# Conformer block on eight cores: order of the accumulating weight transfers in the first feed-forward layer

**Profiler page.** How to read it: one execution, slowest core, us unless ns; L and a number is a source line. 1 busy time by engine, 2 the same in 40 slices (tenths; PEclk the granted TensorE clock), 3 DMA queues, 4 the chain that set the end, 5 groups by cost and what they waited for, 6 DMA issues and landing times.

```text
span 769.9 us, 11248 instructions; the slowest of 8 cores (758.7 to 769.9 us)
## 1 busy us (share of the span) xinstructions
PE 733.4 (95%) x4342; PEld 666.0 (86%) x4342; DVE 596.1 (77%) x836; ACT 410.0 (53%) x573; POOL 48.7 (6%) x63
## 2 busy tenths in 40 slices
PE   8999799989999899989998999999999999999996
PEld 6799699979999799989998899899987777678885
DVE  5957589658957694778666798979939888799996
ACT  4635435553345434444345344563246887687885
POOL 0101001001011100100101000000000000000000
PEclk9999899998999999989999999999999999999999
DMA  8674865767478567766776574597217999999991
GB/s 268 200 137 110 218 161 119 193 155 174 109 181 171 125 157 153 176 153 161 146 154 170 127 240 173 151 280 287 65 36 213 324 321 356 313 329 315 332 336 61
DMA packets 49757, 151.09 MB, mean 196 GB/s; under 512 B 4776, under 2 KB 4904, under 8 KB 49448
## 3 DMA queue, kind: packets, MB, share of 16 engines
q1 hardware_dynamic: 38448, 111.95, 45.6%
q0 software_dynamic: 7920, 28.84, 20.8%
q10 hardware_dynamic: 3336, 9.59, 3.6%
HBM read 149.83 MB, written 3.15 MB: 199 GB/s over the span
## 4 chain that ended last, share of the span: by engine, by line
PE 56%; DMA 20%; DVE 13%; issue 5%; ACT 5%; POOL 0%; SPq 0%; DVEq 0%; ACTq 0%; POOLq 0%
DMA w_raw<-weights 20%; PE ps L791 15%; PE ps L793 15%; PE ps L792 15%; DVE f_lo L1813 7%; ACT f_hi L1355 3%; PE ps L1020 2%; PE ps L847 2%; PE ps L859 2%; DVE x L1978 2%; DVE w_lo L608 1%; PE ps L1276 1%; PE ps L1092 1%; ACT w_hi L1346 1%; PE ps L1160 1%
## 5 line engine op out<-in xcount | busy, mean ns | idle before, releaser
L791 PE MATMUL ps<-s_hi,f_hi 128*128 128x320 f32 x560 | 179.0, 320 | 24.7 <-DVE f_lo L1813 24.7
L1813 DVE TENSOR_TENSOR f_lo<-w_raw,f_hi 128x1024 fp32r<-128x1024 f32 x107 | 127.4, 1219 | 90.2 <-ACT f_hi L1355 90.2
L792 PE MATMUL ps<-s_lo,f_hi 128*128 128x320 f32 x560 | 176.4, 315 | 0.0
L793 PE MATMUL ps<-s_hi,f_lo 128*128 128x320 f32 x560 | 176.3, 315 | 0.0
L1355 ACT ACTIVATE f_hi<-w_raw 128x1024 fp32r<-128x1024 f32 x107 | 108.2, 1052 | 83.6 <-DMA w_raw<-weights 37.3
L791 PEld LDWEIGHTS ps<-s_hi,f_hi 128*128 128x128 f32 x560 | 108.4, 194 | 27.3 <-DVE f_lo L1813 27.1
L792 PEld LDWEIGHTS ps<-s_lo,f_hi 128*128 128x128 f32 x560 | 108.7, 194 | 0.1
L793 PEld LDWEIGHTS ps<-s_hi,f_lo 128*128 128x128 f32 x560 | 108.3, 193 | 0.0
L791 PE MATMUL ps<-d_hi,f_hi 128*128 128x320 f32 x312 | 96.8, 310 | 2.8 <-DVE f_lo L1813 1.8
L608 DVE TENSOR_TENSOR w_lo<-w_raw,w_hi 128x1024 fp32r<-128x1024 f32 x75 | 90.5, 1221 | 7.7 <-ACT w_hi L1346 6.5
L792 PE MATMUL ps<-d_lo,f_hi 128*128 128x320 f32 x312 | 96.4, 309 | 0.0
(11 more groups left out here) (235 smaller groups left out, 1276.7 us busy)
## 6 DMA issues: line engine op xcount, KB each, us to landing
w_raw<-weights SPq DMA_DIRECT2D x152, 512.0 KB, 6.3
w_raw<-weights POOLq DMA_DIRECT2D x55, 512.0 KB, 8.1
w_wide<-weights SPq DMA_DIRECT2D x54, 512.0 KB, 10.8
x<-x_in SPq DMA_DIRECT2D x8, 320.0 KB, 8.6
bias_rows<-rel_ext ACTq DMA_DIRECT2D x4, 640.0 KB
bias<-bias_rows ACTq DMA_DIRECT2D x8, 320.0 KB, 8.0
gates<-b_gate ACTq DMA_DIRECT2D x1, 1536.0 KB, 10.3
w_raw<-weights SPq DMA_DIRECT2D x4, 256.0 KB, 8.2
```

The lines of the kernel that those rows point to most:

```text
L791: nc.tensor.matmul(dst, sh, mh, start=start, stop=False, skip_group_check=chained)
L792: nc.tensor.matmul(dst, sh, ml, start=False, stop=False, skip_group_check=chained)
L793: return nc.tensor.matmul(dst, sl, mh, start=False, stop=stop, skip_group_check=chained)
L1813: nc.vector.tensor_tensor(f_lo[:, f_slot(p), :], whole_cut(p), f_hi[:, f_slot(p), :].bitcast(F32), ALU.subtract).then_inc(f_lo_done, 1)
```

**Starting point.**

| what | value |
|---|---|
| time, median of 3 runs | 772.97 us (771.37 to 831.66) |
| the profiled execution: its own time / span of its slowest core | 771.72 us / 769.9 us |
| TensorE busy, weight loads busy | 95%, 86% |
| VectorE busy, ScalarE busy, POOL busy | 77%, 53%, 6% |
| granted TensorE clock, slowest core | 0.984 |
| q0 (POOL's queue): moved, share of 16 engines | 28.84 MB, 20.8% |
| POOL's accumulating transfers | 55 of 512 KB, 8.1 us median to landing |

**Task.**

```python
def swiglu_ffn(h, w_up, w_down):
    a, b = jnp.split(h @ w_up, 2, axis=-1)
    return (jax.nn.silu(a) * b) @ w_down

# one layer
x = x + 0.5 * swiglu_ffn(rms_norm(x, ffn1_norm), ffn1_w_up, ffn1_w_down)   # first feed-forward
h = rms_norm(x, mix_norm)
proj = h @ w_in                          # convolution, attention, memory attention, gates
...                                      # y = sum of the three gated branches
x = x + y @ w_out
x = x + 0.5 * swiglu_ffn(rms_norm(x, ffn2_norm), ffn2_w_up, ffn2_w_down)   # second feed-forward
return rms_norm(x, final_norm)
```

**Modification.** Before, POOL issued for each phase n: wait for sum 3 of phase n-1, then sum 1 of n, sum 5 of n-1 (after an up phase), sum 4 of n, sum 3 of n. Now it issues sum 3 of n, waits until it has landed, issues sums 4 and (up) 5 of n, waits in an up phase until 5 has landed, and issues sum 1 of n+1. ScalarE rounds operand 4 (both kinds of phase) behind the other work of its step instead of ahead of it. ScalarE issues the load of the memory tokens in step 5 of group 2 instead of step 2, and the four copies of bias rows in step 4 of a group instead of step 1. `ups_before` only counts up phases, so that the waits on sum 5 keep their values.

```diff
+def ups_before(n):
+
+    return sum(kind == "up" for kind, _ in PHASES[:n])
...
     if PHASES[n][0] == "up":
-        return q - (2 if j >= 5 else 3), int(j in (3, 5))
-    return q - (2 if j in (3, 5) else 3), int(j == 3)
+        return q - (2 if j >= 5 else 3), int(j in (3, 4, 5))
+    return q - (2 if j in (3, 5) else 3), int(j in (3, 4))
...
             elif PHASES[n][0] == "up":
-                engine.wait_ge(sum_landed[j], 16 * (n - n // 3 + 1))
+                engine.wait_ge(sum_landed[j], 16 * ups_before(n + 1))
...
                 if block == 0 and m >= 2 and PHASES[m - 2][0] == "up":
-                    sp.wait_ge(sum_landed[5], 16 * (m - 2 - (m - 2) // 3 + 1))
+                    sp.wait_ge(sum_landed[5], 16 * ups_before(m - 1))
...
-            for n in range(len(PHASES)):
-                if n >= 1:
-                    pool.wait_ge(sum_landed[3], 16 * n)
-                add_block(n, 1)
-                if n >= 1 and PHASES[n - 1][0] == "up":
-                    add_block(n - 1, 5)
+            add_block(0, 1)
+            for n, (kind, _) in enumerate(PHASES):
+                add_block(n, 3)
+
+                pool.wait_ge(sum_landed[3], 16 * (n + 1))
                 add_block(n, 4)
-                add_block(n, 3)
+                if kind == "up":
+                    add_block(n, 5)
+                    pool.wait_ge(sum_landed[5], 16 * ups_before(n + 1))
+                if n + 1 < len(PHASES):
+                    add_block(n + 1, 1)
...
-                    if (g, i) == (2, 2):
+                    if (g, i) == (2, 5):
                         act.dma_start(mem_tok[:], a["mem_in"]).then_inc(mem_loaded, 16)
...
-                    if g >= MEM_GROUP and g % 2 == 1 and i == 1:
+                    if g >= MEM_GROUP and g % 2 == 1 and i == 4:
                         h = g - MEM_GROUP
                         act.dma_start(bias_rows[h:h + 2], bass.AP(a["rel_ext"], P - 1 + h * EXT,
```

**Outcome.** Slower: a run takes 4.7% more time than it did.

The changed kernel takes 808.9 us (median of 4 runs, 805.0 to 809.1) against 771.4 us before; the ratio is 1.047, with a 95% interval of 1.043 to 1.051. It is slower, where faster was forecast.

A forecast was written before the change was run, and what follows sets the result against it. TensorE sets the pace in the first feed-forward layer but stops for late sums; four periods at 6 us give 24, the first stop 4 more, 28 in the limit, 25 after losses elsewhere: 748 us, range 737 to 765.

The forecast's parts named there:

- what a transfer gains by going alone: First feed-forward layer: sum 3 sent without sum 4 gains 2 to 3 us, sum 5 ahead of sum 1 1.5 to 2.5.
- the sync queue's loads beside a transfer: Reason given in the slower case: transfers alone are hardly faster, since these loads share the engines; slower had chance 0.05.
- the 9.32 us of sum 3 in a second up phase: Time from issue to landing, put down to sum 4 going just ahead and sharing the queue; only then sum 5 is issued.
- when sum 4 is ready: Sum 4 starts after sum 3 lands, ready about when its product comes up; new stops up to 1 us in some phases.
- the chain over sums 3, 5 and 1: Serial chain 3, then 4 and 5, then 1, making operands 4 and 1 late by about 1 us each in 15 phases.
- its adverse case: Strongest way to the other side: transfers alone hardly faster and the serial chain late, giving 788 us; slower had chance 0.05.
- The stops ahead of operand 5: TensorE's stops of 1.41 and 3.80 us per up, up, pair period; both should shrink to nothing or nearly so.
- The gain per period: 5.2 us idle and about 2.5 us of clock, less 1 to 2 us of new stops: 6 us, over four periods 24.
- the first stop ahead of operand 5: First such TensorE stop, 5.64 us with memory tokens loading beside it; removing it was to give 4 us more.
- The clock: Matmuls at the lower clock behind TensorE's stops, estimated at 2 to 3 us per period, about 2.5 in the sum.

**Why the prediction was wrong.**

Sum j is POOL's accumulating transfer that completes weight operand j; phases run in periods of first up, second up and pair. The change sends sum 3 of a phase alone and waits until it has landed before sums 4 and 5; in up phases it then waits for sum 5 before sum 1 of the next phase. The forecast was 748 us, from 773; measured are 808.9 us.

**The main cause is the two new waits, not the new order.** All four cases were run, with the rest of the change in place:

| wait for sum 3 ahead of sum 4 | wait for sum 5 ahead of the next sum 1 | us (lowest to highest) | ratio to before |
|---|---|---|---|
| yes | yes (the change) | 808.9 (805.0 to 809.1) | 1.047 |
| yes | no | 783.0 (782.7 to 792.6) | 1.018 |
| no | yes | 772.5 (769.2 to 780.6) | 1.001 |
| no | no | 754.4 (751.9 to 754.9) | 0.978 |

The wait for sum 3 costs 36.4 us beside the other and 28.6 us without it; the wait for sum 5 costs 25.9 and 18.2 us. The 28.6 and the 25.9 go by the second row, whose executions lie 10 us apart. With neither, the same order is 17 us faster than the kernel before.

**The step that failed: what a transfer gains by going alone.** The prediction took 2 to 3 us off sum 3, from a shortest landing of 5.1 us among all transfers. Over the five phases of each kind, sum 3 sent alone landed in 6.5 us in a first up phase, 7.8 us in a second and 6.6 us in a pair phase on average, where it took 7.2, 9.0 and 7.0 us with sum 4 sent 1 to 3 us ahead: a gain of 0.4 to 1.2 us. Sum 5, for which 1.5 to 2.5 us were taken off, went from 9.2 to 9.8 us to 8.2 to 8.6 us in the last three periods. One reason is in a transfer that had the DMA engines to itself: of its 7.6 us they stood idle for the first 3.6. In the kernel before, sum 3 spent this front while sum 4 moved its data (for the first 1.75 us behind the sending of sum 3), and a wait for landing between the two lays them end to end. Another one almost without company (0.02 MB beside it), at the end of the layer, had an idle front of 1.4 us and landed in 5.4 us. What makes the front long or short was not tried. Where the prediction had the sync queue's loads beside a transfer as the reason why alone may not be faster, the 7.6 us came with none beside.

The prediction also took the 9.32 us of sum 3 in a second up phase for the price of sum 4 just ahead of it. In the first up and the pair phases sum 4 was as near ahead, and sum 3 landed in 5.3 to 7.3 us in eight of ten (the other two, 8.1 and 9.0 us, had over 0.6 MB of the sync queue beside them). What only the second up phases have is ScalarE's copy of bias rows (queue q10) beside it. The transfers of the kernel before between 231.7 and 241.3 us, from the sending of that sum 3 on (40 slices of 0.24 us):
```profile
DMA  1139977999599905979999998433020201110111
q0 software_dynamic: 275, 1.00, 58.3%
q10 hardware_dynamic: 79, 0.20, 5.5%
```
The engines have all but finished after 27 slices, 6.5 us, and the transfer still lands only at 9.3. All four second up phases with a bias copy beside sum 3 show 9.2 to 9.4 us; the one without, in the first period, shows 7.8 us (core 1: 9.1 to 9.4 us, and 7.1). So some 1.5 us of the 9.32 go with the copy, which the new order does not take away. That the copy is the cause is read from these phases; no run left it out.

**The second step: when sum 4 is ready.** The prediction had it ready about when its product comes up, with stops of up to 1 us. It lands 16.5 us after sum 3 is sent (8.1 us until sum 4 is sent, 8.4 more, the last 5.8 of them beside sum 5), and rounding and cutting add 2.3 us. Operand 4 is wanted three products, 10.6 us, after product 1 starts; TensorE stopped there for 4.0, 5.0 and 5.4 us in the second up phase of the last three periods. ScalarE takes its work in order, so copies of results that TensorE needs stand behind the rounding that waits for sum 4 (363.9 us against 363.6 us for the operand itself): the late sum is the cause, and the queue behind it adds some 0.3 us.

**The third step: the chain over sums 3, 5 and 1.** The prediction priced the chain 3, then 5, then 1 only as its adverse case, at about 1 us for a phase (788 us). From one sum 3 to the next it takes 29.85 us in a second up phase, against 24.6 us of TensorE's work: 8.1 for sum 3, 2.6 until operand 3 is cut and sum 5 sent, 8.6 for sum 5, and 10.5 for sum 1, its operand and POOL's next sending. In the first up phase ahead of it the same way takes 31.5 us. In the pair phase, which has no wait for sum 5, the chain has slack again: there operand 1 of the next phase was made at TensorE's pace (ScalarE's last two roundings ahead of it waited 3.2 and 2.5 us for TensorE), and POOL sat idle for 18.8 us. So the chain holds TensorE up in two of three phases, together with the late sum 4, and a period of three phases rose from 82.55 to 89.45 us, 2.3 us for a phase.

**What was right.** The stops ahead of operand 5 were a loss worth going after. In the kernel with neither wait they fall from 3.80 and 1.41 us to 2.19 and 0.20 us, a period falls from 82.55 to 78.83 us, and the kernel to 754.4 us. The gain per period, 3.7 us, is under the 6 us that the prediction gave it, since sum 3 going first won 1.15 us and sum 5 0.46 us, and not 3.5 to 5.5 together.

**A side term.** The prediction expected 4 us at the first stop ahead of operand 5 (5.64 us), from the later memory tokens. Over the eight cores that stop was 1.1 to 5.6 us before, at most 3.4 us with POOL's old order and the tokens late, and under 0.8 us with the new order and neither wait; with the old order two cores then had a new stop of 1.8 and 2.5 us in the pair phase behind it. But the moved tokens and bias copies together cost some 9 to 10 us: with POOL's old order the kernel took 781.4 us with the copies late and 770.9 us with them early. With the copies late, the stop ahead of operand 5 of the second up phase was 5.7 to 6.4 us in the last four periods, against 3.5 to 3.8. There 0.18 to 0.19 MB of q10 then ran beside sum 5 too, which took 11.5 to 12.1 us, against 9.4 to 9.8 us in the kernel before, with 0.02 MB or less beside it. The tokens are loaded once, in group 2, so the later bias copies are the likely cause of these stops; no run moved the bias copies alone.

**The clock** fell with the long stop ahead of operand 4 (5.0 us, ending at 364.09) and did not start it. Busy time by stretch of the changed kernel (length, then busy us and number of instructions of PE, PEld, DVE, ACT, POOL; then granted clock, DMA share, GB/s):
```profile
352.90:361.30 8.40, 5.02 (x33) 4.50 (x31) 2.69 (x3) 1.74 (x4) 1.72 (x2) 1.00 0.90 218
361.30:364.10 2.80, 0.01 (x1) 0.04 (x1) 1.70 (x2) 2.78 (x5) 0.00 (x0) 0.60 0.65 127
364.10:372.00 7.90, 7.90 (x40) 7.90 (x41) 7.90 (x12) 5.25 (x8) 0.86 (x1) 0.71 0.71 186
```
TensorE ran dry in the first stretch at a granted clock of 1.00 (2.4 GHz); it fell to 0.60 while TensorE stood still, and in the 7.9 us behind the stop it averaged 0.71, part of them at 1.2 GHz. This stop so cost more than its idle time. Not all of the low clock is of this kind: from 30 to 90 us the profiled core was granted 0.81 while TensorE was busy for all 60 us. This does not carry the result: core 1, granted 0.97 there, came to the end of the layer 35.8 us later than in the kernel before, the profiled core 36.7 us.

**What to carry to other kernels.**

Order the transfers by need, but put no wait for landing between two that don't depend on each other: the start-up of the second is then no longer hidden behind the data of the first (here two such waits cost 54.5 us together, and the order alone won 17). Before such a wait is added, lay the landings end to end, follow the chain round until it meets itself, and hold its length against the time that the pacing engine needs for one round. A transfer's shortest time in a trace is no estimate of what it takes alone; look up one that was alone, in the same stage, and before a long one is put down to its neighbour in the queue, look at what the other queues moved beside it.

**What the runs showed of the hardware.**

An accumulating 512 KB transfer of POOL's queue with no other traffic took 7.6 us, and for 3.6 us of these the DMA engines moved nothing; another in the same kernel, with 0.02 MB of others' traffic, took 5.4 us, and its front was idle for 1.4 us. Two sent right behind each other overlap: with sum 4 sent 0.9 us behind it, sum 3 of a second up phase landed in 8.17 us, where it took 7.85 us with none behind it.

Such a transfer landed in 9.2 to 9.4 us in four phases in which a copy of ScalarE's queue moved some 0.2 MB beside it, and in 7.8 us in the one phase of the same kind without the copy.
